# Moving the routed experts' down weights from the sync engine's queue to ScalarE's

### What is the reference?

```python
def _swiglu(x, wg, wu, wd):
    return (jax.nn.silu(x @ wg) * (x @ wu)) @ wd
...
    def block_fn(args):
        toks, e = args
        xb = xf[toks]
        return _swiglu(xb, w_gate[e], w_up[e], w_down[e])
```

### Which lines change?

The sync engine's loop over the experts issues gate and up loads alone. ScalarE issues the down load of expert e + 2 behind its copy of the output of expert e - 1, which used the same slot; the loads of the first three experts stay with the sync engine. Bytes and slots stay as they are.

```diff
@@ block.sync, load_experts
                 def steady(e, s):
                     sp.wait_ge(h_full, e + (base - 2))
                     load_expert(l, e, s)
-                    sp.wait_ge(y_full, e + (base - 2))
-                    load_down(l, e, s)
@@ ScalarE, experts
-                def one(e, s, i, first=False):
+                def one(e, s, i, first=False, last=False):
                     if not first:
                         y_out(e - 1, (s + 2) % 3, stored_before(e - 1, (s + 2) % 3, i))
+                    if not first and not last:
+                        at = SLOT_UNIT[(s + 2) % 3] + 2
+                        act.dma_start(ring[:, at, :],
+                                      W["exp_w"][l, ds(e + 2, 1)].rearrange("o p n -> p (o n)")[:, 2 * UNIT:3 * UNIT])\
+                           .then_inc(unit_full[at], 16)
                     act.wait_ge(h_full, e + (base + 1))
                     act.activation(sil[:, s, :], psum[s][:, 0:P], ACT.Silu).then_inc(sem("sil_ready"), 1)
...
                 for e in range(60, 64):
-                    one(e, e % 3, 0)
+                    one(e, e % 3, 0, last=(e > NE - 3))
```

### Where does the old version spend its time?

One profiled execution on the slowest core, in us unless ns is written; L12 is line 12 of the kernel. 1 busy time (PEld: TensorE's weight loads), 2 busy tenths in 40 slices (PEclk: granted clock), 3 DMA queues, 4 the chain that ended last, 5 costly groups with the idle time before them and its releaser, 6 DMA issues. The chain is left out here.

```text
span 1961.2 us, 32413 instructions
## 1 busy us (share of the span) xinstructions
PE 1624.9 (83%) x12561; PEld 999.0 (51%) x12562; DVE 632.6 (32%) x1740; ACT 279.0 (14%) x609; POOL 336.1 (17%) x417
## 2 busy tenths in 40 slices
PE   6999989787879887877799877788877899987775
PEld 4456655554445554443456655545544555544442
DVE  1212246611323331231521244447313233321225
ACT  0222221011011111010012122211111111110010
POOL 3000100222222222221001100001222222222220
PEclk8999999799999999998899888887999999999997
DMA  9478974799999999997944499995999999999965
GB/s 355 186 269 336 343 292 161 310 424 423 423 378 397 420 420 406 397 404 294 372 138 143 140 375 372 373 351 210 382 423 425 390 421 409 422 422 407 420 277 242
DMA packets 113862, 674.05 MB, mean 344 GB/s; under 512 B 26679, under 2 KB 39095, under 8 KB 73300
## 3 DMA queue, kind: packets, MB, share of 16 engines
q1 hardware_dynamic: 66736, 571.24, 72.2%
q10 hardware_dynamic: 21236, 54.92, 7.9%
q0 software_dynamic: 25776, 46.27, 6.5%
HBM read 651.03 MB, written 46.94 MB: 356 GB/s over the span
## 5 line engine op out<-in xcount | busy, mean ns | idle before, releaser
L2511 PE MATMUL bank<-ring,work 128*64 128x256 f32 x4128 | 487.6, 389 | 109.4 <-DMA ring<-in_exp_w 104.8
L2511 PEld LDWEIGHTS bank<-ring,work 128*64 128x64 f32 x4128 | 330.8, 140 | 302.7 <-issue 115.0
L2523 PE MATMUL bank<-ring,work 128*64 128x512 f32 x1032 | 251.6, 605 | 63.8 <-DVE work L1916 60.4
L903 POOL DMA_INDIRECT work<-u_d,work x128 | 132.2, 1033 | 761.6 <-DVE work L1884 447.0
L1884 DVE COPY work<-work 128x1 int32<-128x1 int32 (+1 forms) x122 | 18.7, 154 | 633.9 <-ACT work L1301 633.5
L2227 PE MATMUL bank<-ring,uT 128*128 128x512 f32 (+1 forms) x768 | 219.0, 499 | 3.2 <-DMA ring<-in_fox_w_o 2.7
L2227 PEld LDWEIGHTS bank<-ring,uT 128*128 128x128 f32 (+1 forms) x768 | 104.2, 168 | 112.2 <-issue 98.2
L910 POOL DMA_INDIRECT pair_d<-work x128 | 132.8, 1037 | 116.5 <-issue 67.7
L2523 PEld LDWEIGHTS bank<-ring,work 128*64 128x64 f32 x1032 | 74.0, 136 | 151.7 <-issue 146.5
L1295 ACT COPY work<-bank 128x512 f32<-128x512 f32 x128 | 75.0, 586 | 371.5 <-PE bank L2523 370.9
L1301 ACT ACTIVATE work<-bank 128x128 f32<-128x128 f32 x128 | 35.5, 277 | 510.8 <-PE bank L2511 510.8
(11 more groups left out here) (389 smaller groups left out, 1555.4 us busy)
## 6 DMA issues: line engine op xcount, KB each, us to landing
ring<-in_exp_w SPq DMA_DIRECT2D x128, 2048.0 KB, 21.1
ring<-in_exp_w SPq DMA_DIRECT2D x128, 1024.0 KB, 20.6
ring<-in_ada_w SPq DMA_DIRECT2D x24, 2048.0 KB, 11.8
ring<-in_cache_k SPq DMA_DIRECT2D x64, 512.0 KB, 14.1
ring<-in_cache_v SPq DMA_DIRECT2D x64, 512.0 KB, 15.5
ring<-in_gla_w_in SPq DMA_DIRECT2D x6, 2048.0 KB, 16.8
ring<-pair_d ACTq DMA_DIRECT2D x6, 2048.0 KB, 21.1
ring<-in_kv_w_mod SPq DMA_DIRECT2D x4, 2048.0 KB, 10.2
```

The lines of the kernel that those rows point to most:

```text
L903: pool.indirect_dma_start(out=xg[:, s, :], out_offset=None, in_=u_d, in_offset=bass.IndirectOffsetOnAxis(ap=xi[:, s:s + 1], axis=0), bound ...
L2511: ins = mm(psum[s][64 * c:64 * c + 64, 0:2 * P].rearrange("p (a n) -> p a n", a=2), xT[:, s, j * P + 64 * half:j * P + 64 * half + 64], gu ...
L2523: ins = mm(psum[3 + s][64 * c:64 * c + 64, :], hT[:, s, 64 * f:64 * f + 64], w[:, f, c * 512:(c + 1) * 512], start=(f == 0), stop=(f == 1) ...
```

### How fast was the old version?

| what | value |
|---|---|
| median of 3 runs | 1966.36 us (1965.7 to 1967.8) |
| profiled execution: its time, its span | 1962.93 us, 1961.2 us |
| granted TensorE clock, mean of the span | 0.942 |
| TensorE matmul (PE) busy | 1624.9 us (83%) |
| ScalarE (ACT) busy | 279.0 us (14%) |
| DMA, mean rate over the span | 344 GB/s |
| idle time of line 2511 that ended with a landing of expert weights | 104.8 us |

### Did it help?

New time over old: 1.0078, so slower.

With the change the kernel takes 1981.33 us (median of 4 runs, 1978.57 to 1986.57), beside 1966.03 us before (median of 4, 1960.95 to 1967.8): 15.3 us more. The ratio is 1.0078, 95% interval 1.0056 to 1.0101: slower by 0.8%. The profiled execution took 1986.57 us, its span is 1984.9 us and its mean granted TensorE clock 0.914; it is the slowest of the four, so the traces differ by more than the medians.

What follows compares the result with a forecast made beforehand. The prediction took the DMA engines, more than any compute engine, to set the pace where the change acts. Losses of 8 and 2 us, summed as about +9 us on 1966.4, gave 1975 us, range 1960 to 1990.

Steps and rivals of the forecast that it cites:

- The change moves no byte fewer, and where the engines are full that part is 0.: Expert loads on the DMA engines: one expert's weights cost 7.4 us before and after; where engines are full, 0.
- What ScalarE pays is off the path.: ScalarE's queue: down load leaves about 0.6 us later; 2.87 us idle before the next SiLU holds an issue of 0.33 us.
- A down load behind the small weight is up to 24 us late, and 8 us of that are lost.: ScalarE's queue, layer 0: a down load behind small loads inherits up to 24 us delay; a third, 8 us, lost once.
- Gate/up shares the engines with down weights that are needed later: 2 us.: Start of full DMA stretches: gate/up delayed up to 2.4 us by down weights; half of it in each layer, 2 us.
- the forecast's strongest way to the other side: Full stretches' starts: gate/up lands 2.4 us earlier, small loads fit slack; two such gains give 1961 us; faster 0.19.

### Why the time came out as it did

The forecast was 1975 us, in 1960 to 1990, slower with a chance of 0.58; the kernel took 1981.3 us. Direction and range held. Of the sum, +9 us (its two terms, 8 and 2 us, make 10), the largest term was given to the wrong cause, and the cause of the 15.3 us was in none of its terms. That the number came within 6.3 us is luck.

**The main cause.** A third busy queue makes GpSimd's gathers and scatters late. In one stretch of layer 1 (1440 to 1540 us) a gather lands a median 17.9 us after its issue, not 8.1, and a scatter after 20.1 us, not 9.0. From a gather's issue to its use the kernel before has some 15 to 16 us there, and 12.55 us at a place where an expert takes 7 us. TensorE waits for gathered rows 81.7 us in the whole execution, where it waited 2.8 us; and ScalarE's SiLU stands behind an output copy that waits for a scatter. With gathers asked for earlier and the SiLU put ahead of that copy, the changed kernel takes 1965.2 us, though gathers and scatters still land as late; the kernel before with the same two edits takes 1963.7 us. The change then costs 1.5 us instead of 15.3. Where every expert turns the same rows, so that TensorE waits for no gather behind a layer's first three experts in either kernel, it costs 3.2 us (4.6 us against the runs of the kernel before beside each).

With gathers asked for earlier alone the changed kernel takes 1974.1 us, so about half of the loss comes back. How the loss divides between gathers and scatters is not shown: the SiLU ahead of the copy was not run alone, and with the change as it is TensorE's wait for hidden rows is 19.0 us, 12.3 of them in one stall that has another cause, the small weight below.

**How a queue does that to another.** In that stretch a packet of the sync engine's queue took 0.903 x 1600 / 3469 = 0.42 us of an engine before (16 engines times 100 us, by share and packets). After, one took 0.593 x 1600 / 1719 = 0.55 us, and one of ScalarE's queue 0.304 x 1600 / 1694 = 0.29 us. If a gather's packet waits for one packet of each other busy queue, its round grew from 0.42 to 0.84 us, 2.0 times; the landing grew 2.2 times. That the engines take turns so is inferred from these two ratios, and no run varied the packets. The Trainium skill, "DMA: Bandwidth & Descriptors", section "Queues, rings and completion order", states that each engine goes round the queues that have work, a packet at a time. The trace agrees in so far as a gather took 8.1 us and, with one more queue at work, 17.9 us.

**The change moves no byte fewer, and where the engines are full that part is 0.** This held: 651.03 MB read from HBM in both profiles, 423 and 417 GB/s in that stretch of layer 1. The same page of the Trainium skill, section "Issuing engines are not separate DMA queues", states that queues of several issuing engines share the same 16 DMA engines and save issue time alone. The two rates agree, but the times to landing changed as well (gate/up 21.1 to 14.1 us, gathers 8.1 to 17.9 us), and there the measurement decides.

**What ScalarE pays is off the path.** For the issue this held: 0.34 us, and 2.87 us of idle time ahead of the SiLU in both kernels. What was left out is that ScalarE's order has another wait, for scatters: 178.8 us in the profile after, none before.

**A down load behind the small weight is up to 24 us late, and 8 us of that are lost.** This is the step that failed, though the stall is there. ScalarE is held for 15.43 us at that place in the profile after (timeline of ScalarE; the issue itself is shown with its length):

```profile
570.85 16.16 ACTq L1300 DMA_DIRECT2D ring<-in_exp_w  x1
...
587.05 0.28 ACT L1304 ACTIVATE work<-bank 128x128 f32<-128x128 f32 x1 [15.43 <-issue]
```

The lag of an expert, the start of its SiLU less that in the trace before, grows by 9.1 us there, about the size forecast. But in the kernel with the two edits, which is level with the kernel before, ScalarE is held longer still:

```profile
560.99 19.57 ACTq L1301 DMA_DIRECT2D ring<-in_exp_w  x1
580.60 0.28 ACT L1305 ACTIVATE work<-bank 128x128 f32<-128x128 f32 x1 [19.25 <-issue]
```

There the lag grows by 12.4 us at that expert, the 25th of layer 0, and is back to 0.2 us at the 48th: where rows come in time, the stall is made good. With the change alone it is 18.0 us at the 48th. Before, the same place had waits of its own: the 25th and 26th expert of layer 0 took 11.0 and 13.4 us there, in place of 7. Taking the small loads out of ScalarE's queue gave 1981.9 us, no gain, but there the stall moved to the gate/up loads they were put ahead of, so the kernel with the two edits is the stronger evidence.

**Gate/up shares the engines with down weights that are needed later: 2 us.** Where the first full stretch begins this came true: at the 7th expert of layer 0 TensorE waits 3.98 us for gate/up weights, for none before, and the lag grows by 5.9 us; by the 12th expert it is made good. Over the whole execution the sign was wrong. Gate/up loads land a median 14.1 us after their issue, for 21.1 before, and the wait for them falls from 104.8 to 12.8 us. That was the forecast's strongest way to the other side, and it did happen; it brought no time, because the rows it then needed were the next thing to be late.

**Where a wait turns into lost time.** While the DMA engines are full, a stall can be made good, as that at the 7th expert was: a wait for rows then takes the place of a wait for weights. It stays where TensorE sets the pace. At the 31st expert of layer 1 TensorE stands 1.80 us for the rows, and the down matmuls behind take 3.61 us, 1.94 at the same place before; that makes 3.5 us. The lag grows from 16.4 to 19.65 us there and is still 19.5 us at the 40th expert; by the 51st it has fallen to 16.7 us. From 540 to 710 us the DMA engines are busy 95% of the time, not 99%.

**The clock.** The mean granted clock fell from 0.942 to 0.914, and the down matmuls' mean rose by 70 ns. The fall follows the waits: behind the 1.80 us stand just told, the granted clock is 0.50, that is 1.2 for 2.4 GHz, from 1636 to 1638 us. The Trainium skill, "TensorE: Matmul & The Clock Gate", Part 1, states that the array's clock is set by how busy it has been, and the trace agrees. In the two profiles TensorE's idle time is the same, 1961.2 - 1624.9 = 336.3 us before and 1984.9 - 1647.0 = 337.9 us after: the waits moved to other places, and what was added, 22.1 us, is busy time, that of the down matmuls above all (251.6 to 285.2 us). So slower matmuls behind the waits stand for most of the difference between these two executions. They do not decide the time by themselves: with the two edits the clock is 0.923 and the down matmuls take 648 ns, for 0.943 and 601 ns in the kernel before with the same edits, and the times are level. How much the stands cost and how much the slower matmuls was not separated.

What stays open: the 1.5 us between the two kernels with both edits is within the spread of their runs, and how the loss divides among single stalls was not tried.

### What carries over to other kernels?

Before a stream of loads is given a queue of its own, look at the transfers of every other queue: the bytes do not change, but each small, late-issued transfer now shares the engines with one more queue, and here its time to landing doubled (8.1 to 17.9 us for a gather). Compare that landing time with the room between its issue and its use; where the room is short, ask for the data earlier before the queue is added. A wait that falls, here from 104.8 to 12.8 us, is no gain until the next wait in the chain has been read as well.

### What did the hardware show that was not expected?

- A gather landed after 8.1 us with the sync engine's queue and GpSimd's own at work, and after 17.9 us with ScalarE's beside them, at nearly the same rate, 423 and 417 GB/s.
- The issue of a down load can hold ScalarE: behind the 32 KB weight's load it took 16.16 us and 19.57 us in two kernels, where others took 0.34 us. With the small loads out of that queue none took over 0.6 us.
- The small weight itself landed faster with more traffic in its own queue, 27.3 us after and 46.2 us before.
